# One decoder layer on eight cores: the instruction queues laid out anew by dependences, with TensorE's order kept

## The chip, the cores and the metric

The kernel runs on the 8 cores of one Trainium2 chip. Each core works on its own part of the tokens and none waits for another. The time is that of the slowest core, in microseconds, as the median of the runs. A core has five engines with a queue of instructions each: TensorE (PE, matrix products into PSUM), VectorE (DVE), ScalarE (ACT), GpSimd (POOL) and SyncE (SP). An engine takes its queue strictly in the order in which the program has laid it; an instruction that has to wait for a semaphore holds all that stands behind it. Loads and stores are issued from the queues of POOL, SP and ACT.

## The reference

A layer with two half-step SwiGLU blocks around a mixer of sliding-window attention and a short convolution, on 2 x 8192 tokens of 1024 channels:

```python
x = x + 0.5 * swiglu(rms_norm(x, ffn1_norm[l]), ffn1_w_gate[l], ffn1_w_up[l], ffn1_w_down[l])
h = rms_norm(x, mix_norm[l])
z = h @ w_in[l]
q, k, v, u, gate_b, gate_c = jnp.split(z, IN_SPLITS, axis=-1)
attn = sliding_window_sink_attention(q, k, v, attn_sinks[l], rel_bias_table)
conv = gate_b * causal_short_conv(gate_c * u, conv_w[l])
mixed = jnp.concatenate([rms_norm(attn, attn_out_norm[l]), rms_norm(conv, conv_out_norm[l])], axis=-1)
x = x + mixed @ w_out[l]
x = x + 0.5 * swiglu(rms_norm(x, ffn2_norm[l]), ffn2_w_gate[l], ffn2_w_up[l], ffn2_w_down[l])
return rms_norm(x, final_norm)
```

The attention has 8 query heads of 64 over 2 key/value heads, a window of 128 keys, a bias by distance and one sink per head in the denominator. The inner width of SwiGLU is 2816.

## The kernel before

**Tiling.** A core has 2048 tokens and takes them in two stages of 1024. A stage holds its tokens in two tiles t of 512 and goes through FFN1, the mixer and FFN2. All is bfloat16 with float32 sums; channels lie on the partitions.

**FFN.** The products of the gate, up and down matrices are made by a seven-product scheme on 2 x 2 blocks: VectorE first makes sums of weight quarters (`w_add`, L379) and of h quarters (L490) from the normalised rows (`h` by L482). TensorE's products of this kind are L583 and L595, its down products L813 and L850. ScalarE copies products out of PSUM (L511) and applies Silu (L517); VectorE joins them (L514, L525) and adds the result to x (L717). A norm is a product with ones (L470, L548) and Ln and Exp on ScalarE (L455, L457).

**Weights** come in six slots `w0` to `w5`, loaded by POOL in `w_issue` (L362): an entry is loaded when its slot is free. The first entry also waits for one of the loads of x (semaphore `xl5`). FFN entries (`wf`) have 512 KB, mixer entries (`wm`, here m0 to m8) 768 KB.

**Mixer.** After the projections of k, v and q come ten steps, one block of 128 queries each. A step has, in this order of recording: `att_A` of block s (scores S on TensorE, L1133; for each half the bias add on VectorE, L1137, and the exponential on ScalarE into `pT`, L1140), one or two conv units (products L983 and L1083, copies L1064 and L1077, L1069 and L1086 on VectorE), `att_C` of block s - 2 (transpose of `anb`, L1190, and a cast, L1194) and `att_B` of block s - 1: products with v (L1150), denominators (L1160), reciprocal (L1163), division (L1168), then Square, Ln and Exp on ScalarE (L1174, L1176, L1178) and the scaled rows `anb` (L1179). The scores of a step fill the four PSUM banks that the conv units use too, so the next conv unit waits until an exponential has read its bank.

**What sets the order.** The class `Sched` records each operation with what it reads and writes. Each engine's queue is the order in which the program recorded its operations; `op` derives the semaphore values to wait for from the last writer and the readers of each piece, and `emit` writes the queues out. So in each step VectorE's queue has the whole of `att_B` of one block ahead of the bias adds of the next.

Of the kernel before, what the change touches and what calls it, by code (L numbers as in the profile page):

```python
# [8 lines left out]
BF16 = mybir.dt.bfloat16  # L9
# [33 lines left out]
    return ffn_entries("1") + [("m", i) for i in range(NMIX)] + ffn_entries("2")  # L43


class Res:
    __slots__ = ("w", "r")

    def __init__(self):
        self.w = None  # L50
        self.r = {}


class Sched:
    ENG = ("pe", "act", "dve", "pool", "sp")

    def __init__(self, nc, es):
        self.nc = nc
        self.es = es
        self.engs = {}  # L60
        for name in self.ENG:
            sem = es.enter_context(nc.semaphore("s_" + name))
            self.engs[name] = dict(sem=sem, count=0, ops=[], waited={})
        self.res = {}

    def dma_sem(self, name):
        return dict(sem=self.es.enter_context(self.nc.semaphore(name)), count=0)

    def R(self, key):
        r = self.res.get(key)  # L70
        if r is None:
            r = self.res[key] = Res()
        return r

    def op(self, eng, fn, reads=(), writes=(), dma=None, extra=()):
        E = self.engs[eng]
# [5 lines left out]
        need = list(extra)  # L82
        for k in rk | wk:
            r = self.R(k)
            if r.w is not None:
                need.append(r.w)
        for k in wk:
            need.extend(self.R(k).r.values())
        if dma is not None:
            dma["count"] += 16  # L90
            tok = (dma["sem"], dma["count"], None)
        else:
            E["count"] += 1
            tok = (E["sem"], E["count"], eng)
        mx = {}
        for (sem, val, src) in need:
            if src == "pe" and eng == "pe" and dma is None:
                continue
            k = id(sem)
            if k not in mx or mx[k][1] < val:  # L100
                mx[k] = (sem, val)
        waits = []
        for k, (sem, val) in mx.items():
            if E["waited"].get(k, 0) >= val:
                continue
            E["waited"][k] = val
            waits.append((sem, val))
        E["ops"].append((waits, fn, tok))
        sid = id(tok[0])
        for k in rk:  # L110
            self.R(k).r[sid] = tok
        for k in wk:
            r = self.R(k)
            r.w = tok
            r.r = {}
        return tok

    def emit(self, block, final_waits=()):
        def runner(name):
            def body(e):  # L120
                for (waits, fn, tok) in self.engs[name]["ops"]:
                    for (sem, val) in waits:
                        e.wait_ge(sem, val)
                    inst = fn(e)
                    inst.then_inc(tok[0], 16 if tok[2] is None else 1)
                if name == "sp":
                    for (sem, val, _) in final_waits:
                        e.wait_ge(sem, val)
# [63 lines left out]
def build_program():  # L192
# [17 lines left out]
    with ExitStack() as es:  # L210
# [114 lines left out]
            return frozenset(("ps", i) for i in b)  # L325

        S = Sched(nc, es)
        wsem = [S.dma_sem("rg%d" % i) for i in range(NSLOT)]
        xsem = [S.dma_sem("xl%d" % i) for i in range(10)]
        osem = [S.dma_sem("os%d" % i) for i in range(8)]  # L330
# [965 lines left out]
        def load(dst, src, sem, wk, eng="sp", extra=()):  # L1296
            return S.op(eng, lambda e: e.dma_start(out=dst, in_=src), writes=[wk], dma=sem, extra=extra)
# [17 lines left out]

        def load_bias(st):
            eb, mk = MX[st]["eb"], MX[st]["mk"]
            at = [(S.engs["pe"]["sem"], S.engs["pe"]["count"], "pe")]
# [60 lines left out]
        for st in range(2):  # L1379
# [48 lines left out]
            if first:  # L1428
                def between2(j):
                    if j == 1:  # L1430
                        for t in range(2):
                            load(x1[:, t].rearrange("p a b -> p (a b)"), x_d[1, t], xsem[8 + t], x1.k(t), "sp",
                                 [(S.engs["pe"]["sem"], S.engs["pe"]["count"], "pe")])

                def pre_done(t):
                    def f(r):
# [150 lines left out]
```

## Time and profile before

| | |
|---|---|
| runs | 1267.04, 1268.57, 1267.45 us; median 1267.45 |
| profiled execution, slowest core | span 1264.2 us (cores 1254.6 to 1264.2) |
| outside the span, as the difference to the median | 3.25 us |
| busy | PE 1127.0 (89%), DVE 763.3 (60%), ACT 483.8 (38%), POOL 98.6 (8%) |
| chain that ended last | PE 75%, DVE 9%, issue 6%, DMA 4%, ACT 4% |

The profile comes from one execution and gives no time of its own but the span of its slowest core; the difference to the median is taken for what lies around it. A row of the time line gives the start and the length, then what the engine waited for ahead of it in brackets; "x8" means that eight instructions run on without a gap. Matmuls are pipelined and their ends are modelled. Line numbers are those of the kernel before; in the kernel after, the same code stands 198 lines further down (L1137 is L1335).

### The profile page before, as it was taken

To read this page: it belongs to the slowest core of one execution; us is meant where nothing else is said; L and a number is where in the kernel's file an instruction comes from. 1 tells how busy PE (TensorE), PEld (TensorE's weight loads), DVE (VectorE), ACT (ScalarE), POOL (GpSimd) and SP (SyncE) were. 2 spreads that over 40 slices of the span, in tenths; PEclk is the share of its full clock that TensorE was granted. 3 is DMA by queue.
4 is the path that set the end of the run, shared out by engine and by line. 5 is a ranking of instruction groups with operands and counts; after the bars stand their busy time and mean duration, and the time that the engine had idled before them with its cause. 6 is when DMAs were issued, how large, how long until landed. Compare 5 with 4: busy or idle time off the path is not lost.

```text
span 1264.2 us, 18047 instructions; the slowest of 8 cores (1254.6 to 1264.2 us)
## 1 busy us (share of the span) xinstructions
PE 1127.0 (89%) x5773; PEld 522.9 (41%) x5884; DVE 763.3 (60%) x1385; ACT 483.8 (38%) x827; POOL 98.6 (8%) x182
## 2 busy tenths in 40 slices
PE   4899999998568889999998999999956898999995
PEld 1445555544224334444443444444423343444442
DVE  3466658454434677767574787754544558666844
ACT  4244441223334354553415455212333444554212
POOL 1010000110000001101010010102000000101010
PEclk9999999999779999999999999999988899999998
DMA  8544336457102129546254555746811023445453
GB/s 183 112 71 93 72 63 142 80 91 137 19 1 34 34 51 216 97 88 104 47 95 86 116 118 133 146 107 109 152 18 17 17 51 63 80 92 93 79 92 133
DMA packets 36859, 111.63 MB, mean 88 GB/s; under 512 B 3616, under 2 KB 13984, under 8 KB 36000
## 3 DMA queue, kind: packets, MB, share of 16 engines
q0 software_dynamic: 31584, 88.62, 40.8%
q1 hardware_dynamic: 4752, 20.78, 4.7%
q10 hardware_dynamic: 432, 1.07, 0.3%
q8 instruction: 50, 0.82, 0.3%
q14 instruction: 41, 0.34, 0.1%
HBM read 190.67 MB, written 8.39 MB: 157 GB/s over the span
## 4 chain that ended last, share of the span: by engine, by line
PE 75%; DVE 9%; issue 6%; DMA 4%; ACT 4%; DVEq 0%; ACTq 0%; SPq 0%; POOL 0%; POOLq 0%
PE psall L583 36%; PE psall L850 14%; PE psall L983 9%; PE psall L1251 4%; PE psall L813 3%; PE psall L595 2%; DMA w_sb<-wf 2%; PE psall L548 2%; PE psall L706 2%; DMA w_sb<-wm 1%; DVE psall L1137 1%; DVE w_sb L379 1%; DMA x_sb<-xs 1%; ACT pT_sb L1140 1%; PE psall L1083 1%
## 5 line engine op out<-in xcount | busy, mean ns | idle before, releaser
L583 PE MATMUL psall<-hq_sb,w_sb 128*128 128x512 bf16 x1319 | 306.6, 380 | 10.8 <-DVE x_sb L717 2.1
L583 PE MATMUL psall<-ht_sb,w_sb 128*128 128x512 bf16 x983 | 229.8, 379 | 14.6 <-DVE w_sb L379 6.5
L583 PEld LDWEIGHTS psall<-hq_sb,w_sb 128*128 128x128 bf16 x1344 | 129.9, 98 | 174.2 <-issue 24.6
L379 DVE TENSOR_TENSOR w_sb<-w_sb 128x512 bf16<-128x512 bf16 (+1 forms) x480 | 185.4, 414 | 22.0 <-DMA w_sb<-wf 1.2
L514 DVE TENSOR_TENSOR u_sb<-psall,u_sb 128x512 f32<-128x512 f32 x168 | 115.7, 690 | 122.5 <-ACT u_sb L511 96.8
L362 POOL DMA_DIRECT2D w_sb<-wf x148 | 82.8, 560 | 1017.6 <-DVE a_sb L525 311.6
L983 PE MATMUL psall<-hq_sb,w_sb 128*128 128x512 bf16 x527 | 139.7, 421 | 23.1 <-ACT pT_sb L1140 16.9
L583 PEld LDWEIGHTS psall<-ht_sb,w_sb 128*128 128x128 bf16 x1008 | 95.9, 98 | 135.7 <-issue 26.6
L511 ACT ACTIVATE u_sb<-psall 128x512 f32<-128x512 f32 x168 | 100.3, 597 | 133.1 <-PE psall L583 125.0
L541 ACT ACTIVATE sq_sb<-x_sb 128x512 bf16<-128x512 f32 x112 | 68.0, 627 | 193.7 <-DVE x_sb L717 141.7
L850 PE MATMUL psall<-a_sb,w_sb 128*128 128x512 bf16 x514 | 120.4, 379 | 2.4 <-DVE x_sb L717 1.7
L717 DVE SCALAR_TENSOR_TENSOR x_sb<-psall,x_sb 128x512 f32<-128x512 f32 x88 | 60.1, 688 | 79.9 <-PE psall L850 79.9
L983 PEld LDWEIGHTS psall<-hq_sb,w_sb 128*128 128x128 bf16 x544 | 55.4, 106 | 99.9 <-issue 54.4
L482 DVE SCALAR_TENSOR_TENSOR hq_sb<-x_sb,gains_sb,rs_sb 128x512 bf16<-128x512 f32 x96 | 65.6, 745 | 49.1 <-ACT rs_sb L457 49.1
L850 PE MATMUL psall<-T_sb,w_sb 128*128 128x512 bf16 x390 | 93.2, 379 | 0.4
L517 ACT ACTIVATE u_sb<-u_sb 128x512 f32<-128x512 f32 x84 | 52.9, 630 | 82.8 <-DVE u_sb L514 81.6
L813 PE MATMUL psall<-a_sb,w_sb 128*128 128x512 bf16 x346 | 77.9, 379 | 0.4
L525 DVE TENSOR_TENSOR a_sb<-psall,sl_sb 128x512 bf16<-128x512 f32 x92 | 63.0, 684 | 25.1 <-ACT sl_sb L517 16.1
L850 PEld LDWEIGHTS psall<-a_sb,w_sb 128*128 128x128 bf16 x528 | 51.4, 98 | 63.5 <-issue 2.7
L511 ACT ACTIVATE psall<-psall 128x512 f32<-128x512 f32 x78 | 45.4, 582 | 70.1 <-PE psall L850 51.7
L517 ACT ACTIVATE sl_sb<-psall 128x512 f32<-128x512 f32 x92 | 54.7, 594 | 37.8 <-PE psall L583 24.1
L1251 PE MATMUL psall<-mix_sb,w_sb 128*128 128x512 bf16 x250 | 60.1, 379 | 2.4 <-DVE mix_sb L1110 2.1
(94 smaller groups left out, 858.6 us busy)
## 6 DMA issues: line engine op xcount, KB each, us to landing
w_sb<-wf POOLq DMA_DIRECT2D x128, 512.0 KB, 6.6
w_sb<-wm POOLq DMA_DIRECT2D x16, 768.0 KB, 15.0
outT<-x_sb SPq DMA_DIRECT2D x16, 512.0 KB, 3.5
w_sb<-wf POOLq DMA_DIRECT2D x20, 384.0 KB, 7.8
x_sb<-xs SPq DMA_DIRECT2D x2, 2048.0 KB, 20.6
x_sb<-xs SPq DMA_DIRECT2D x6, 512.0 KB, 14.5
eb_sb<-biasT SPq DMA_DIRECT2D x2, 1024.0 KB, 7.8
mk_sb<-maskT SPq DMA_DIRECT2D x2, 1024.0 KB, 12.4
```

The source lines that it names most:

```text
L362: S.op("pool", lambda e, o=o, src=src: e.dma_start(out=o, in_=src), writes=[kk], dma=wsem[n % NSLOT], extra=gates.get(n, ()))
L379: S.op("dve", lambda e: e.tensor_tensor(out=w[:, o, 0:c], in0=w[:, i0, 0:c], in1=w[:, i1, 0:c], op=op), reads=[w.k(i0, slice(0, c)), w.k(i ...
L482: S.op("dve", lambda e: e.scalar_tensor_tensor(out=h_ap(kc, t), in0=x_ap(x, kc, t), scalar=gains[:, gcol + kc:gcol + kc + 1], in1=r[:, 0:n ...
L511: S.op("act", lambda e: e.activation(out=o, in_=src, func=AF.Copy, scale=scale), reads=[sk], writes=[ok])
L514: S.op("dve", lambda e: e.tensor_tensor(out=o[:], in0=ps[b], in1=u[:], op=ALU.add), reads=[PB(b), u.k()], writes=[o.k()])
L517: S.op("act", lambda e: e.activation(out=o[:], in_=src, func=AF.Silu), reads=[sk], writes=[o.k()])
L541: S.op("act", lambda e, job=job, q=q: e.activation(out=q[:], in_=x_ap(job[0], job[1], job[2]), func=AF.Square), reads=[x_k(job[0], job[1], ...
L583: inst = e.matmul(ps[b], lhsT=w[:, wi, c * 128:(c + 1) * 128], rhs=h_op(which, c)[0], start=(start and c == 0), stop=(c == 3), skip_group_ ...
L813: inst = e.matmul(ps[b], lhsT=w[:, 2 * (o // 4) + fh, c * 128:(c + 1) * 128], rhs=A[:, j, 2 * fh + t, :], start=(j == 0 and fh == 0), stop ...
L850: inst = e.matmul(ps[b], lhsT=w[:, wi, c * 128:(c + 1) * 128], rhs=rhs(j), start=(start and jg == 0 and c == 0), stop=(jg == 2 and c == NJ ...
L983: inst = e.matmul(ps[bank][:, 0:n], lhsT=wf(kc), rhs=h_ap(kc, t, c0, c0 + n), start=(kc == 0), stop=(kc == 7))
L1251: inst = e.matmul(ps[b], lhsT=oc[o][0](kc), rhs=mix[:, kc, tsl(t)], start=(kc == 0), stop=(kc == 7))
```

## The change

The class that records the operations no longer lays the queues while it records. `op` now keeps each operation with the set of those that it must follow (`pre`): last writers, readers of what it overwrites, the previous load on the same semaphore, and explicit ones (`extra`, which were semaphore values). New is that a reader of a PSUM bank also follows earlier readers of it on other engines. Each operation of TensorE follows the one recorded ahead of it, so TensorE's order stays as it is.

A dummy engine (`Gauge`) reckons a duration for each operation from its shape. `arrange` then lays all queues: `run` goes through the operations in order of reckoned time and lets each engine take, among those that are ready within 150 ns, the one of lowest rank; ScalarE adds 3000 to the rank of one that needs another function table. Loads share one wire of 240 bytes per ns. After each of twelve passes `slack` ranks the operations by the latest time at which they could start, and the order of the best pass is kept. `emit` counts the semaphores along the new queues.

```diff
     def op(self, eng, fn, reads=(), writes=(), dma=None, extra=()):
...
+        pre = set(extra)
         for k in rk | wk:
...
+            if k in self.w:
+                pre.add(self.w[k])
         for k in wk:
...
+            pre.update(self.r.get(k, ()))
+        for k in rk:
+            if k[0] == "ps" if isinstance(k, tuple) else False:
+                pre.update(q for q in self.r.get(k, ()) if q.eng != eng)
+        if dma is not None and dma["prev"] is not None:
+            pre.add(dma["prev"])
+        if eng == "pe":
+            pre.add(self.last("pe"))
...
+    def run(self, rank, fixed=None):
...
+            t, e, cand = best
+            lim = t + self.WINDOW
+            pick, key = None, None
+            for o in cand:
+                if ready[o.n] <= lim:
+                    k = rank[o.n]
+                    if o.table is not None and o.table != table and e == "act":
+                        k += 3000.0
+                    if key is None or k < key:
+                        pick, key = o, k
...
+            if o.dma is not None:
+                wire = max(wire, end) + o.mark / self.RATE
+                done[o.n] = end = wire
...
+    def arrange(self, passes=12):
...
+        rank = [float(o.n) for o in self.ops]
+        best = None
+        for i in range(passes):
+            span, seq, begin, done = self.run(rank)
+            if best is None or span < best[0]:
+                best = (span, seq, begin, done)
+            rank = self.slack(span, seq, begin, done)
+        self.best = best
...
-        load(xh[:].rearrange("p a b -> p (a b)"), xh_d, su["xh"], xh.k(), "sp", [(wsem[1]["sem"], 16, None)])
+        load(xh[:].rearrange("p a b -> p (a b)"), xh_d, su["xh"], xh.k(), "sp", [wsem[1]["prev"]])
...
+        S.arrange()
         with nc.Block() as block:
             S.emit(block, list(last_out.values()))
```

What moves, at three places. VectorE in one of the middle steps of the first mixer, before:

```order
L1194 CAST mix_sb<-psall 128x4x128
L1160 TENSOR_TENSOR rden_sb<-psall,esink_sb 128x4 x2
L1163 RECIPROCAL rden_sb<-rden_sb 128x8
L1168 TENSOR_TENSOR atmp_sb<-psall,rden_sb 128x256 x2
L1179 SCALAR_TENSOR_TENSOR anb_sb<-atmp_sb,sm_sb,gattn_sb 128x512
L1137 TENSOR_TENSOR psall<-psall,B_sb 128x1024 x2
L1086 TENSOR_TENSOR conv_sb<-psall,bS_sb 128x512 x2
L1194 CAST mix_sb<-psall 128x4x128
```

VectorE in the same step, after (psall is PSUM, B_sb the bias):

```order
L1392 CAST mix_sb<-psall 128x4x128
L1358 TENSOR_TENSOR rden_sb<-psall,esink_sb 128x4 x2
L1335 TENSOR_TENSOR psall<-psall,B_sb 128x1024
L1361 RECIPROCAL rden_sb<-rden_sb 128x8
L1335 TENSOR_TENSOR psall<-psall,B_sb 128x1024
L1366 TENSOR_TENSOR atmp_sb<-psall,rden_sb 128x256 x2
L1284 TENSOR_TENSOR conv_sb<-psall,bS_sb 128x512
L1377 SCALAR_TENSOR_TENSOR anb_sb<-atmp_sb,sm_sb,gattn_sb 128x512
L1284 TENSOR_TENSOR conv_sb<-psall,bS_sb 128x512
L1392 CAST mix_sb<-psall 128x4x128
```

The two bias adds have moved from behind `anb` to behind the denominators and the reciprocal; ScalarE's exponentials (L1140) likewise stand ahead of its Square, Ln and Exp. It is so in the steps 2 to 7 of both mixers.

POOL at the start of the program, before:

```order
L1305 MEMSET ones_sb 128x128
L1306 MEMSET eps_sb 128x64
L362 DMA w0_sb<-wf 128x2048 [waits xl5]
L362 DMA w1_sb<-wf 128x2048
L362 DMA w2_sb<-wf 128x2048
L362 DMA w3_sb<-wf 128x2048
L362 DMA w4_sb<-wf 128x2048
L362 DMA w5_sb<-wf 128x2048
```

POOL at the start, after:

```order
L1503 MEMSET ones_sb 128x128
L1504 MEMSET eps_sb 128x64
L560 DMA w1_sb<-wf 128x2048
L560 DMA w2_sb<-wf 128x2048
L560 DMA w3_sb<-wf 128x2048
L560 DMA w4_sb<-wf 128x2048
L560 DMA w5_sb<-wf 128x2048
L560 DMA w0_sb<-wf 128x2048 [waits xl5]
```

The load that waits for x has moved from the head of the six to their end. At the entry of the first mixer the same queue had the loads m0 to m5 (into w1, w2, w3, w4, w5, w0) and then the memset of `vaug` (L994); now m3 (into w4) and the memset come first, then m0, m1, m2, m4, m5. The second mixer has the same.

ScalarE in the lead of FFN2 of the first stage, before:

```order
L511 ACTIVATE p1_0_sb<-psall 128x512
L511 ACTIVATE p1_1_sb<-psall 128x512
L455 ACTIVATE psall<-psall,eps_sb 128x512
L457 ACTIVATE rs0_sb<-psall 128x512
L511 ACTIVATE p1_2_sb<-psall 128x512
L511 ACTIVATE p1_3_sb<-psall 128x512
L517 ACTIVATE sl0_sb<-psall 128x512
L511 ACTIVATE p1_4_sb<-psall 128x512
L511 ACTIVATE p1_5_sb<-psall 128x512
L517 ACTIVATE sl1_sb<-psall 128x512
L511 ACTIVATE psall<-p1_0_sb 128x512
```

ScalarE at the same place, after:

```order
L709 ACTIVATE p1_0_sb<-psall 128x512
L709 ACTIVATE p1_1_sb<-psall 128x512
L715 ACTIVATE sl0_sb<-psall 128x512
L709 ACTIVATE psall<-p1_0_sb 128x512
L709 ACTIVATE p1_2_sb<-psall 128x512
L709 ACTIVATE p1_3_sb<-psall 128x512
L709 ACTIVATE psall<-p1_1_sb 128x512
L715 ACTIVATE sl1_sb<-psall 128x512
L709 ACTIVATE psall<-p1_2_sb 128x512
L653 ACTIVATE psall<-psall,eps_sb 128x512
L655 ACTIVATE rs0_sb<-psall 128x512
L709 ACTIVATE p1_4_sb<-psall 128x512
```

The Ln and Exp of tile 1's norm (L455 and L457 before, L653 and L655 after) have moved behind two Silus; in the second stage they stand behind three.

## Rows read from the trace of the kernel before

**Rows 1.** The page: busy time of the engines.
```profile
PE 1127.0 (89%) x5773; PEld 522.9 (41%) x5884; DVE 763.3 (60%) x1385; ACT 483.8 (38%) x827; POOL 98.6 (8%) x182
```
**Rows 2.** Windows: stretch, us, busy PE, PEld, DVE, ACT, POOL, PEclk, DMA share, GB/s.
```profile
312.00:405.00 93.00, 61.73 (x399) 29.03 (x406) 41.41 (x83) 29.35 (x60) 2.87 (x7) 0.80 0.14 23
...
482.00:584.00 102.00, 101.53 (x464) 46.01 (x472) 67.88 (x130) 50.88 (x85) 9.95 (x18) 1.00 0.60 125
```
**Rows 3.** TensorE's waits: what for, us in total, times, longest.
```profile
PE psall L983 <- ACT pT_sb L1140: 28.0, 7, 5.9
PE psall L1083 <- ACT pT_sb L1140: 25.3, 6, 4.6
```
**Rows 4.** Time line of one step of the first mixer, all engines.
```profile
340.62 0.61 PE L1133 MATMUL psall<-qT_sb,kT_sb 64*128 64x512 bf16 x4 [0.24 <-DVE cuT_sb L1069]
340.99 0.22 DVE L1160 TENSOR_TENSOR rden_sb<-psall,esink_sb 128x4 f32<-128x4 f32 x2
...
344.33 0.75 DVE L1179 SCALAR_TENSOR_TENSOR anb_sb<-atmp_sb,sm_sb,gattn_sb 128x512 bf16<-128x512 f32 x1 [1.60 <-ACT sm_sb L1178]
344.99 2.36 DVE L1137 TENSOR_TENSOR psall<-psall,B_sb 128x1024 f32<-128x1024 f32 x2
346.37 2.10 ACT L1140 ACTIVATE pT_sb<-psall 128x1024 bf16<-128x1024 f32 x2 [2.14 <-DVE psall L1137]
...
347.54 1.44 PE L1083 MATMUL psall<-cuT_sb,diag_sb 128*128 128x512 bf16 x3 [4.47 <-ACT pT_sb L1140]
...
348.77 3.62 PE L983 MATMUL psall<-hq_sb,w_sb 128*128 128x512 bf16 x8
```
**Rows 5.** Time line of TensorE at the end of that step.
```profile
352.89 0.39 PE L1190 MATMUL psall<-identb_sb,anb_sb 128*128 128x128 bf16 x4
...
353.69 0.79 PE L1133 MATMUL psall<-qT_sb,kT_sb 64*128 64x512 bf16 x4
```
**Rows 6.** Time line at the start: GpSimd's six issues, TensorE's first products.
```profile
18.35 3.32 POOL L362 DMA_DIRECT2D w_sb<-wf  x6 [17.00 <-DMA x_sb<-xs]
...
25.60 3.09 PE L595 MATMUL psall<-hq_sb,w_sb 128*128 128x512 bf16 x8
```
**Rows 7.** DMA issues at 18.4 and at 21.1 us: KB, us to landing.
```profile
w_sb<-wf POOLq DMA_DIRECT2D x1, 512.0 KB, 6.9
...
w_sb<-wf POOLq DMA_DIRECT2D x1, 512.0 KB, 23.5
```
**Rows 8.** Windows: weights alone, the stretch behind it, weights beside x.
```profile
20.00:30.00 10.00, 7.67 (x20) 2.08 (x21) 7.96 (x12) 7.14 (x12) 1.67 (x4) 1.00 0.92 131
30.00:75.00 45.00, 39.44 (x248) 21.37 (x251) 24.05 (x55) 13.73 (x29) 2.12 (x4) 0.96 0.58 108
475.00:502.00 27.00, 25.35 (x115) 11.16 (x117) 20.42 (x41) 13.10 (x23) 3.04 (x6) 1.00 0.92 224
```
**Rows 9.** Time line at the entry of the first mixer, TensorE and GpSimd.
```profile
261.14 3.62 PE L813 MATMUL psall<-a_sb,w_sb 128*128 128x512 bf16 x16
...
275.56 1.89 PE L983 MATMUL psall<-hq_sb,w_sb 128*128 128x512 bf16 x8 [1.73 <-DMA w_sb<-wm]
...
266.17 0.53 POOL L362 DMA_DIRECT2D w_sb<-wm  x1 [18.98 <-PE psall L850]
...
274.67 2.04 POOL L994 MEMSET vaug_sb<- 128x2304 bf16 x1
```
**Rows 10.** Time line in the lead of FFN2, first stage, ScalarE and TensorE.
```profile
447.37 0.66 ACT L455 ACTIVATE psall<-psall,eps_sb 128x512 f32<-128x512 f32 x1 [1.85 <-PE psall L548]
...
449.72 1.28 ACT L517 ACT_TABLE_LOAD   x1
451.01 0.60 ACT L517 ACTIVATE sl_sb<-psall 128x512 f32<-128x512 f32 x1
...
453.56 0.59 ACT L517 ACTIVATE sl_sb<-psall 128x512 f32<-128x512 f32 x1
...
457.72 1.89 PE L583 MATMUL psall<-ht_sb,w_sb 128*128 128x512 bf16 x8 [1.16 <-DVE ht_sb L490]
```

More of the change, by code:

```diff
@@ L54 @@
+class Op:
+    __slots__ = ("n", "eng", "fn", "pre", "dma", "busy", "tail", "table", "succ", "late", "at", "left", "ready", "mark", "count", "tagline", "rk", "wk")
 class Sched:
     ENG = ("pe", "act", "dve", "pool", "sp")
+    ISSUE = {"pool": 550.0, "sp": 60.0, "act": 60.0}
     def __init__(self, nc, es):
@@ L95, in op @@
[L95 to L109, printed above, removed]
+            pre.update(self.r.get(k, ()))
@@ new lines, in op @@
+        for k in rk:
[5 more added lines that the diff above has]
+            pre.add(self.last("pe"))
+        pre.discard(None)
+        o.pre = sorted(pre, key=lambda q: q.n)
+        g = Gauge()
+        g.psum = self.psum
+        fn(g)
+        o.busy, o.tail, o.table = g.busy, g.tail, g.table
@@ L110, in op @@
+        if dma is not None:
+            dma["prev"] = o
+            o.busy = self.ISSUE[eng]
+            o.tail = 2600.0
+            o.mark = g.bytes
         for k in rk:
-            self.R(k).r[sid] = tok
+            self.r.setdefault(k, set()).add(o)
         for k in wk:
[L113 to L118, printed above, removed]
+            self.w[k] = o
+            self.r[k] = set()
+        self.ops.append(o)
@@ new lines, in slack @@
+    def slack(self, span, seq, begin, done):
+        ops = self.ops
+        late = [span] * len(ops)
+        follow = {}
+        for e in self.ENG:
+            for a, b in zip(seq[e], seq[e][1:]):
+                follow[a.n] = b
+        for o in sorted(ops, key=lambda q: -begin[q.n]):
+            t = span - (done[o.n] - begin[o.n])
+            for s in o.succ:
+                t = min(t, late[s.n] - self.reach(o, s) - (done[o.n] - begin[o.n]))
+            if o.n in follow:
+                t = min(t, late[follow[o.n].n] - o.busy)
+            late[o.n] = t
+        return late
@@ new lines, in emit, with token @@
+    def emit(self, block, final=()):
+        seq = self.best[1]
+        counts = {}
+        for e in self.ENG:
+            n = 0
+            for o in seq[e]:
+                if o.dma is None:
+                    n += 1
+                    o.count = n
+                else:
+                    k = id(o.dma)
+                    counts[k] = counts.get(k, 0) + 16
+                    o.count = counts[k]
+        def token(o):
+            return (self.sems[o.eng] if o.dma is None else o.dma["sem"]), o.count
@@ L119, in runner, with wait @@
         def runner(name):
             def body(e):
-                for (waits, fn, tok) in self.engs[name]["ops"]:
-                    for (sem, val) in waits:
+                seen = {}
+                def wait(q):
+                    sem, val = token(q)
+                    if seen.get(id(sem), 0) < val:
+                        seen[id(sem)] = val
+                        return [(sem, val)]
+                    return []
+                for o in seq[name]:
+                    best = {}
+                    for q in o.pre:
+                        if q.dma is None and q.eng == "pe" and name == "pe" and o.dma is None:
+                            continue
+                        sem, val = token(q)
+                        if seen.get(id(sem), 0) < val and (id(sem) not in best or best[id(sem)][1] < val):
+                            best[id(sem)] = (sem, val)
+                    for k, (sem, val) in best.items():
+                        seen[k] = val
```

164 lines of the change are left out of this document (132 added, 32 removed).

## The prediction

> **What bounds the kernel now.** I read the page's first two parts first. TensorE is busy for 1127.0 us, 89% of the span [rows 1], so the time can fall only where TensorE waits or runs at its lower clock. The windows by stretch say where that is [rows 2]: in the steady FFN (482 to 584 us) TensorE is busy 101.53 of 102 us at a granted clock of 1.00, and no order on the other engines can gain there. In the mixer (312 to 405 us) it is busy 61.73 of 93 us at a mean clock of 0.80, between the two levels 1.2 and 2.4 GHz, and VectorE only 41.41: no engine is full, so the stretch is bound by a chain of waits. The table of TensorE's waits names the chain [rows 3]: two lines stand at the top, both wait for pT_sb, the exponentials of the scores, together 28.0 + 25.3 = 53.3 us in 13 waits.
>
> One of these steps in order of time [rows 4]: the scores S are multiplied at 340.62; the denominators of the block before are added at 340.99; VectorE then follows that block to its end, anb_sb at 344.33, which itself waited for ScalarE's Square, Ln and Exp; only then come the two bias adds of the new scores (344.99, 2.36 us for both), then the two exponentials (346.37, 2.10 us for both). TensorE resumes at 347.54 after 4.47 us of idling. The scores were there at 341.23; the adds waited 3.8 us for an order in a queue and not for data. The eight matmuls at 348.77 take 3.62 us, where eight of the same line and shape take 1.89 [rows 9]: after such waits TensorE runs at the lower clock.
>
> **Part 1, the mixer steps.** In the new queue the first add stands behind the denominators and the second behind the reciprocal. Add 1 may then begin at 340.99 + 0.22 = 341.21, or when the scores are complete at 341.23, and takes 2.36/2 = 1.18; the exponential takes 1.05, with some 0.1 us of hand-over on either side; TensorE resumes near 343.7 instead of 347.54, a gain of 3.8. Some wait stays, 4.47 - 3.8 = 0.7. Over 13 waits that is 53.3 - 13 x 0.7 = 44 us.
> What is late next: anb_sb, now behind both adds. It starts 2.36 later, at 346.7, and ends at 347.5, or 6.8 us after S. The transpose of anb (352.89) and with it the next S (353.69, 0.80 behind it [rows 5]) cannot come earlier than that, so a step has a floor of 6.8 + 0.2 + 0.8 = 7.8 us against 13.07 now (340.62 to 353.69). Between the resume and the transpose lie now 352.89 - 347.54 = 5.35 us of TensorE, at the lower clock. If the clock stays low the step becomes 3.1 + 5.35 + 0.8 = 9.2, if it rises fully the floor holds, 7.8: the gain of this step is 3.8 to 5.3. Not all 13 have that much work left behind the wait, so where they run into the floor they give back 0.5 to 1 each, some 8. I take 44 - 8 + 6 (half of what the clock could return in some eight of these steps, 1.5 each) = **-42 us** for both mixers; bounds -30 (five of the seven steps of each run into the floor at the low clock) and -55 (nothing waits and the clock rises).
>
> **Part 2, the start.** GpSimd now issues w1 to w5 at once and w0, which TensorE needs first, last, still behind the load of x that it waited for (17.00 us of idling, then six issues from 18.35 [rows 6]). These loads land in the order of their issue: the first 6.9 us after 18.35, at 25.3, the sixth 23.5 after 21.1, at 44.6 [rows 7], about (44.6 - 25.3)/5 = 3.9 us each. In the new order w0 stands behind five, and they now run beside x. How fast both go together, the trace shows at another place [rows 8]: weights and x in one stretch move at 224 GB/s, weights alone (20 to 30 us) at 131. x is eight loads and w six of 0.52 MB, 7.3 MB: at 224 GB/s 33 us from the first issue, w0 at 35; if the last two or three w's run alone at 131 GB/s, 4 to 5 us more, near 39; at the worst 44.6, as the sixth now. I take 39. TensorE begins its first products at 25.60 now [rows 6] and would at 39.3: 13.7 later. It gets part of that back, since between 30 and 75 us it is now idle for 45 - 39.44 = 5.6 us [rows 8], on work that will be long done: I take 4. Net **+9**, bounds +3 and +17. What hides the move of the other small loads (ident, gattn, the halo) is this same delay.
>
> **Part 3, entry of the mixers.** The load of the weights m3 and the 2.04 us memset of vaug_sb, behind which GpSimd's queue stands, come ahead of m0, the first that TensorE needs. The slot of m3 comes free with the first sixteen matmuls of L813, at 261.14 + 3.62 = 264.8; then 0.53 of issue and 2.04 of memset: m0 is issued at 267.4 instead of 266.17 [rows 9]. It has 768 KB ahead of it in its queue, at the 3.9 us per 512 KB of part 2 some 5.8 us, of which 264.8 to 267.4 is a head start: 1.2 later in issue plus up to 3.2. TensorE already waits 1.73 us for m0 at 275.56, so all of it shows. I take +3 for each of the two mixers, **+6**; bounds +2 (issue alone) and +10.
>
> **Part 4, lead of FFN2.** The norm of tile 1 (L455, at 447.37) stood ahead of the first Silu; now it stands behind the second, which ends at 453.56 + 0.59 = 454.15 [rows 10]. Its h rows follow it, so they come 454.2 - 447.4 = 6.8 later. TensorE already waits for these sums at 457.72, for 1.16, and again behind it, so it has no slack; but the weight adds that stand in this stretch are moved out of it, which gives 2 to 4 back. I take +3 for each stage, **+6**; bounds 0 and +12. Ln and Exp on one side and Silu on the other use different tables, so this order loads tables twice more at each lead, four more in all.
> A load takes 1.28 us, from 449.72, and the Silu behind it starts at 451.01 [rows 10]: nothing else is lost. The Trainium skill ("ScalarE: Activation LUTs", What ACT_TABLE_LOAD costs) adds to the same 1283 ns a drain of 1380 ns at every switch; this trace shows none. By the row four loads are 5.1 us of ScalarE, by the page 10.6, and by it the sum below would end 5.5 us later, near 1251.
>
> **The rest.** The order of TensorE is the same. In the steady FFN and the down products the queues move by a few places, TensorE runs at its full rate there [rows 2], and VectorE has a third of its time free: 0, bounds -2 and +3. The added waits between readers of one PSUM bank lie on pairs that TensorE's products already part: 0.
>
> **Sum.** -42 + 9 + 6 + 6 = -21 us. The profiled execution spans 1264.2 us; the median is 1267.45, so 3.25 lie outside the span and stay: 1267.45 - 21 = **1246 us**.
>
> **Rivals.**
> (a) *More comes back* (1225): the clock rises in all steps and w0 lands at 35: -52 + 5 + 4 + 2 = -41. For it: the steps would have no wait over 1 us left. Against it: the conv units in them still wait for ScalarE's copies.
> (b) *The chain only moves* (1266, no change): anb_sb becomes the new last wait in every step and the clock stays low; the steps gain 1.6 each in 13, -21, and the other terms are +21. For it: anb_sb is the last link of the new chain as it was one of the old. Against it: its floor of 7.8 us, and the 9.2 at the low clock, lie 4 to 5 us under the step of 13.07.
> (c) *Slower* (1280): a queue with a fixed order is blocked by its head. Several weight adds (L379) stand now inside the mixers' steps; each waits for a load issued a few us earlier. If the mixer runs ahead of the loads, VectorE stands still with the bias adds behind it. A load takes 6.9 us at the head of its queue [rows 7]; with 1.2 of it covered by the work ahead in the queue and three such places in each mixer that is 6 x 5.7 = 34 lost, 1246 + 34 = 1280. It decides from the point at which these stops pass 21 us in all, 3.5 us each. For it: the order comes from reckoned times, not from measured ones. Against it: there is only one load in flight in these steps, and the DMA engines are busy for 0.14 of the stretch [rows 2].
> (d) *It does nothing* (1267): what the order says is not what ends the waits, for instance because the exponentials wait for something else. Against it: the row at 344.33 shows the adds starting with the end of anb_sb.
>
> **How the numbers follow.** Forecast, near -21: 0.57. (a) 0.16. (b) 0.10, half of it within 0.2% of 1267.45 (2.5 us, about what a measurement of this kernel can tell from no change), a quarter on either side. (c) 0.13. (d) 0.04. Of the forecast's own spread a few per cent end above 1265. Faster: 0.57 + 0.16 + 0.03, less 0.01 = 0.75; within 0.2%: 0.05 + 0.04 = 0.09; slower: 0.13 + 0.02 + 0.01 = 0.16. The range takes the bounds: the mixers' -55 to -30 with the middle of the others gives -34 to -9, the start's +3 to +17 gives -27 to -13, the rest -29 to -11. Taken together, and with (a) and half of (b) inside: 1222 to 1270.
>
> **What would show it.** Right: L983 and L1083 no longer at the head of TensorE's waits, with under 1.5 us each; S to S 8 to 9.5 us in the steps that take 13 now; the clock of that stretch above 0.9; L595's first matmul between 35 and 44 us; TensorE's wait for the mixer's first weights at 4 to 6 us instead of 1.73; four table loads more than now. Wrong: if TensorE's first products start before 30 us, part 2 falls; if VectorE's waits list a weight load in the mixers, (c) is at work; if the waits for pT_sb are there with their old length, (d).

## The result, and the profile after

The changed kernel takes 1256.65 us against 1267.45 us in the runs beside it; the ratio is 0.9914, with a 95% interval from 0.9898 to 0.9931. It is faster, by 11 us or 0.9%, where 21 us were forecast: the sign and the range were right, the size was half. (Times here and below are medians of the runs that were not disturbed; a disturbed run of the kernel before took 1348 us.)

The page of the kernel after: span, busy time, granted clock in 40 slices.

```profile
span 1255.1 us, 17999 instructions; the slowest of 8 cores (1237.3 to 1255.1 us)
...
PE 1123.6 (90%) x5773; PEld 521.8 (42%) x5884; DVE 751.1 (60%) x1385; ACT 489.0 (39%) x831; POOL 99.7 (8%) x182
...
PEclk9999999898988999999998999999898998999998
```

Before, four cores lay near 1263 us and four near 1256; now four lie near 1254 and four near 1239. So the four slower cores, which set the time, gained 9 us and the four faster ones 17. TensorE's waits in the kernel after (what for, us in total, times, longest), to be held against [rows 3]:

```profile
PE psall L668 <- ACT hq_sb L649: 30.0, 6, 8.7
PE psall L1388 <- DVE anb_sb L1377: 15.3, 7, 3.2
PE psall L781 <- DVE ht_sb L688: 11.2, 3, 7.1
PE psall L1181 <- DMA w_sb<-wm: 9.1, 2, 4.9
...
PE psall L1181 <- ACT pT_sb L1338: 4.9, 5, 2.3
PE psall L1048 <- DVE x_sb L915: 4.3, 1, 4.3
...
PE psall L1281 <- ACT pT_sb L1338: 3.2, 6, 0.8
```

The two waits for `pT_sb` have shrunk from 53.3 to 4.9 + 3.2 = 8.1 us. New at the head are `anb_sb` (15.3), the sums `ht_sb` (11.2), the mixers' first weights (9.1) and one addition to x (4.3); the norm at the start (L668, the former L470) grew as well.

One mixer step, the one that answers to [rows 4, 5], in order of time:

```profile
360.97 0.61 PE L1331 MATMUL psall<-qT_sb,kT_sb 64*128 64x512 bf16 x4 [0.24 <-DVE cuT_sb L1267]
361.33 0.22 DVE L1358 TENSOR_TENSOR rden_sb<-psall,esink_sb 128x4 f32<-128x4 f32 x2
361.47 1.23 DVE L1335 TENSOR_TENSOR psall<-psall,B_sb 128x1024 f32<-128x1024 f32 x1
...
362.79 1.02 ACT L1338 ACTIVATE pT_sb<-psall 128x1024 bf16<-128x1024 f32 x1 [3.81 <-DVE rden_sb L1361]
...
363.96 0.81 PE L1281 MATMUL psall<-cuT_sb,diag_sb 128*128 128x512 bf16 x3 [0.55 <-ACT pT_sb L1338]
...
366.61 0.75 DVE L1377 SCALAR_TENSOR_TENSOR anb_sb<-atmp_sb,sm_sb,gattn_sb 128x512 bf16<-128x512 f32 x1 [1.04 <-ACT sm_sb L1376]
...
367.62 0.38 PE L1388 MATMUL psall<-identb_sb,anb_sb 128*128 128x128 bf16 x4 [0.48 <-DVE anb_sb L1377]
...
368.42 0.61 PE L1331 MATMUL psall<-qT_sb,kT_sb 64*128 64x512 bf16 x4
```

TensorE resumes 2.99 us after S (before 6.92), anb ends 6.4 us after S (forecast 6.8), and from S to S it is 7.45 us, where the same step took 13.07. Not all twelve steps have this order: in three of them (denominators at 347.9, 930.9 and 955.4 us) the first add stands behind the reciprocal and the second behind the division.

Both traces hold records of the same 5773 matmuls in the same order, so each can be found in both. The shift of one against the other, slowest core against slowest core, is the account of the whole change:

| instruction of TensorE | before | after | shift | since the row above |
|---|---|---|---|---|
| first product with weights (L595) | 25.60 | 41.26 | +15.65 | +15.7 |
| first down product (L850) | 203.69 | 216.36 | +12.67 | -3.0 |
| last product of FFN1 (L813) | 273.23 | 293.25 | +20.02 | **+7.4** |
| first product of mixer 1 (L983) | 275.56 | 298.75 | +23.19 | +3.2 |
| first scores (L1133) | 297.85 | 323.42 | +25.57 | +2.4 |
| last scores | 382.31 | 386.18 | +3.87 | **-21.7** |
| first product of FFN2 | 441.96 | 446.42 | +4.46 | +0.6 |
| its first down product | 592.07 | 596.45 | +4.38 | -0.1 |
| first down product, stage 2 | 812.45 | 817.60 | +5.15 | +0.8 |
| first product of mixer 2 | 879.14 | 885.62 | +6.48 | +1.3 |
| first scores | 900.57 | 909.50 | +8.93 | +2.5 |
| last scores | 975.77 | 964.41 | -11.36 | **-20.3** |
| first product of FFN2, stage 2 | 1035.71 | 1023.77 | -11.94 | -0.6 |
| its first down product | 1185.54 | 1177.22 | -8.32 | +3.6 |
| last matmul | 1253.73 | 1244.45 | -9.28 | -1.0 |

The mixers give 42.0 us, and 33 are lost elsewhere. The +7.4 ahead of the first mixer was in no part of the prediction. Its rows, the time line of the kernel after in the first down products:

```profile
222.44 1.02 DVE L577 TENSOR_TENSOR w_sb<-w_sb 128x512 bf16<-128x512 bf16 x3
...
230.76 1.48 DVE L577 TENSOR_TENSOR w_sb<-w_sb 128x512 bf16<-128x512 bf16 x3 [6.45 <-DMA w_sb<-wf]
232.16 1.28 DVE L915 SCALAR_TENSOR_TENSOR x_sb<-psall,x_sb 128x512 f32<-128x512 f32 x2
232.99 3.57 PE L1048 MATMUL psall<-a_sb,w_sb 128*128 128x512 bf16 x8 [4.31 <-DVE x_sb L915]
```

VectorE stands for 6.45 us before three weight sums whose load has not landed. Behind them in its queue stand the additions to x that free TensorE's PSUM banks, and TensorE stops for 4.31 us, then runs eight matmuls in 3.57 us, at the lower clock (granted 0.50 from 232.99 to 236.40 us). The load is issued beside the mask and takes twice the median of its kind (6.7 us). DMA issues at 216.8 us, KB each and us to landing:

```profile
mk_sb<-maskT SPq DMA_DIRECT2D x1, 1024.0 KB, 13.7
w_sb<-wf POOLq DMA_DIRECT2D x1, 512.0 KB, 13.8
```

The load is not later than it was. The kernel before issued it at 204.18 us, beside the same mask, and it took 13.5 us; what differed is the place of its sum, behind an addition to x:

```profile
w_sb<-wf POOLq DMA_DIRECT2D x1, 512.0 KB, 13.5
```
```profile
216.13 0.69 DVE L717 SCALAR_TENSOR_TENSOR x_sb<-psall,x_sb 128x512 f32<-128x512 f32 x1 [1.22 <-PE psall L850]
...
217.72 0.42 DVE L379 TENSOR_TENSOR w_sb<-w_sb 128x512 bf16<-128x512 bf16 x1 [0.64 <-DMA w_sb<-wf]
```

On core 1 of the changed kernel the load takes 10.7 us, VectorE waits 3.32 us at this place instead of 6.45, and the shift is +1.3 instead of +7.4. All eight cores divide in this way: from the first down product to the last product of FFN1 the four slower ones take 76.9 to 77.3 us and the four faster ones 70.6 to 71.1.

### The profile page after: what moved, and what is told of

Same layout as the page of the kernel before. It is cut to its first block, busy times and chain, and to the rows that moved or that the text cites. A ratio compares the mean times of both kernels' runs of the same rounds, so it can differ in the third digit from the quotient of the medians.

```text
span 1255.1 us, 17999 instructions; the slowest of 8 cores (1237.3 to 1255.1 us)
## 1 busy us (share of the span) xinstructions
PE 1123.6 (90%) x5773; PEld 521.8 (42%) x5884; DVE 751.1 (60%) x1385; ACT 489.0 (39%) x831; POOL 99.7 (8%) x182
## 4 chain that ended last, share of the span: by engine, by line
PE 77%; DVE 7%; DMA 7%; issue 5%; ACT 4%; SPq 0%; DVEq 0%; ACTq 0%; POOL 0%; POOLq 0%
PE psall L781 39%; PE psall L1048 15%; PE psall L1181 9%; PE psall L1011 3%; DMA identf_sb<-ident 3%; PE psall L1449 3%; DMA w_sb<-wf 2%; DMA w_sb<-wm 2%; PE psall L793 2%; DVE hq_sb L680 2%; PE psall L904 2%; PE psall L746 2%; ACT pT_sb L1338 1%; DVE w_sb L577 1%; PE psall L1220 1%
## 5 line engine op out<-in xcount | busy, mean ns | idle before, releaser
L781 PE MATMUL psall<-hq_sb,w_sb 128*128 128x512 bf16 x1319 | 307.0, 381 | 13.5 <-DMA w_sb<-wf 6.3
L781 PE MATMUL psall<-ht_sb,w_sb 128*128 128x512 bf16 x983 | 230.9, 382 | 12.6 <-DVE ht_sb L688 11.2
L577 DVE TENSOR_TENSOR w_sb<-w_sb 128x512 bf16<-128x512 bf16 (+1 forms) x480 | 181.8, 413 | 60.1 <-DMA w_sb<-wf 34.3
L1181 PE MATMUL psall<-hq_sb,w_sb 128*128 128x512 bf16 x527 | 134.5, 410 | 14.5 <-DMA w_sb<-wm 9.1
L1048 PE MATMUL psall<-a_sb,w_sb 128*128 128x512 bf16 x514 | 123.1, 385 | 5.0 <-DVE x_sb L915 4.3
L1181 PEld LDWEIGHTS psall<-hq_sb,w_sb 128*128 128x128 bf16 x544 | 54.3, 104 | 87.1 <-issue 37.9
L1011 PE MATMUL psall<-a_sb,w_sb 128*128 128x512 bf16 x346 | 77.9, 379 | 0.4
L715 ACT ACTIVATE sl_sb<-psall 128x512 f32<-128x512 f32 x92 | 54.8, 595 | 41.6 <-PE psall L781 25.4
## 6 DMA issues: line engine op xcount, KB each, us to landing
x_sb<-xs SPq DMA_DIRECT2D x6, 512.0 KB, 20.3
```

What stands on the lines that cost most here:

```text
L577: S.op("dve", lambda e: e.tensor_tensor(out=w[:, o, 0:c], in0=w[:, i0, 0:c], in1=w[:, i1, 0:c], op=op), reads=[w.k(i0, slice(0, c)), w.k(i ...
L715: S.op("act", lambda e: e.activation(out=o[:], in_=src, func=AF.Silu), reads=[sk], writes=[o.k()])
L781: inst = e.matmul(ps[b], lhsT=w[:, wi, c * 128:(c + 1) * 128], rhs=h_op(which, c)[0], start=(start and c == 0), stop=(c == 3), skip_group_ ...
L1011: inst = e.matmul(ps[b], lhsT=w[:, 2 * (o // 4) + fh, c * 128:(c + 1) * 128], rhs=A[:, j, 2 * fh + t, :], start=(j == 0 and fh == 0), stop ...
L1048: inst = e.matmul(ps[b], lhsT=w[:, wi, c * 128:(c + 1) * 128], rhs=rhs(j), start=(start and jg == 0 and c == 0), stop=(jg == 2 and c == NJ ...
L1181: inst = e.matmul(ps[bank][:, 0:n], lhsT=wf(kc), rhs=h_ap(kc, t, c0, c0 + n), start=(kc == 0), stop=(kc == 7))
```

## The experiments

Each changes the queues that `arrange` has laid, or lays others in their place; all were timed beside the kernel before, whose median was between 1267.2 and 1267.6 in these runs. Numbers such as 624 are those of operations in their recorded order.

**w0 first.**

```diff
         self.best = best
+        pool = self.best[1]["pool"]
+        loads = [o for o in pool if o.dma is not None]
+        w0 = min(loads, key=lambda o: o.n)
+        pool.remove(w0)
+        pool.insert(pool.index(loads[0]), w0)
```

> The changed kernel with one move: the load of w0 stands first of the six at the start again, as in the kernel before; all else stays. Theory (the start costs 12.7 us, the shift of TensorE's products in the trace from 80 to 200 us): 1256.7 - 12.7 = 1244, and TensorE's first product with weights near 25.6 us instead of 41.3. Rival (the late start is absorbed later, since the weights that wait in their slots spare stalls): the gain stays under 5 us, 1252 or more.

Measured: 1248.6 us (ratio 0.986, 0.9845 to 0.9876). The first product is back at 25.62, but then comes a stall of 9.06 us. TensorE at the start in this kernel, and VectorE behind it:

```profile
45.30 7.78 PE L798 MATMUL psall<-hq_sb,w_sb 128*128 128x512 bf16 x24 [9.06 <-DVE a_sb L728]
```
```profile
40.87 1.48 DVE L582 TENSOR_TENSOR w_sb<-w_sb 128x512 bf16<-128x512 bf16 x3 [3.19 <-DMA w_sb<-wf]
...
43.07 1.48 DVE L582 TENSOR_TENSOR w_sb<-w_sb 128x512 bf16<-128x512 bf16 x3 [0.71 <-DMA w_sb<-wf]
44.47 1.28 DVE L728 TENSOR_TENSOR a_sb<-psall,sl_sb 128x512 bf16<-128x512 f32 x2
```

So of the 12.7 us that are left of the start by the first down product, the load's place costs 8.6; 4.1 stay. VectorE's queue has six weight sums, which wait for loads, ahead of the first products that free TensorE's banks; the run with all undone, below, has these sums back in their recorded places, and there the 4.1 are gone. In the changed kernel the late w0 covers this.

**The recorded order.**

```diff
-        self.best = best
+        self.best = (0.0, {e: [o for o in self.ops if o.eng == e] for e in self.ENG})
```

> The new class, but every queue in the order in which the operations were recorded: the order of the kernel before, with the new waits between readers of a PSUM bank. Theory (the whole result lies in the order): 1267.5 as the kernel before, within 2 us. Rival (the new waits or the other way of counting semaphores cost or save by themselves): it differs by over 3 us.

Measured: 1266.36, ratio 0.9997 (0.9987 to 1.0008). The new class and its waits cost nothing; all that follows is order.

**The mixers alone.**

```diff
+                    if lb >= 2:
+                        S.place[add.n] = (behind[lb - 2][jc], 1)
+                        S.place[ex.n] = (behind[lb - 2][0], jc + 1)
...
+                behind[lb] = (d_.n, r_.n)
...
-        self.best = best
+        self.best = (0.0, {e: sorted((o for o in self.ops if o.eng == e), key=lambda o: self.place.get(o.n, (o.n, 0)))
+                           for e in self.ENG})
```

(`add` and `ex` are the bias add and the exponential of `att_A`, `d_` and `r_` the denominators and the reciprocal of `att_B`.)

> The recorded order, and only the mixers' steps 2 to 7 changed: the two bias adds of a block stand behind the denominators and the reciprocal of the block before, its exponentials ahead of Square, Ln and Exp. Theory (the shifts in the trace: 20.9 us in the first mixer, 20.6 in the second, and losses elsewhere of some 32): 1267.5 - 41.5 = 1226. Rival (the mixers gain only because TensorE comes late to them and the loads are further ahead): 1240 or more.

Measured: 1222.18, ratio 0.9649 (0.9628 to 0.967), a gain of 45 us. The shifts in its trace are -21.4 and -21.0 us in the two mixers, as in the changed kernel, and under 1 us elsewhere but for the end of the second mixer, behind its last scores (-1.8). The gain of the mixers does not depend on what the late start had loaded ahead. Its waits at the head:

```profile
PE psall L1396 <- DVE anb_sb L1385: 11.7, 5, 2.6
...
PE psall L1183 <- DVE psall L1337: 5.8, 3, 2.3
...
PE psall L1283 <- ACT pT_sb L1340: 2.9, 5, 1.0
...
PE psall L1183 <- ACT pT_sb L1340: 2.6, 4, 0.8
```

**The additions to x first.**

```diff
         self.best = best
+        dve = self.best[1]["dve"]
+        head = [o for o in dve if o.n in (624, 630, 631)]
+        for o in head:
+            dve.remove(o)
+        at = [o.n for o in dve].index(625) + 1
+        dve[at:at] = head
```

> The changed kernel with one move on VectorE, in the first down products: three weight sums (L577) that stand ahead of three additions to x (L915) stand behind them again. Theory (the weight sums wait 6.45 us for a load that lands late beside the bias loads, and hold the additions that TensorE waits for; 7.35 us on the slowest core, 1.3 on the odd ones): 1256.7 - 6 = 1251, and the spread of the cores goes from 17.8 to about 12 us. Rival (the load itself is what TensorE waits for next): 1255 or more.

Measured: 1251.95 (0.9884, 0.9865 to 0.9903). The stall in the down products is gone (the shift there is 0.0 instead of +7.4), and TensorE's wait for `x_sb` is no longer in the list. The span of the profiled execution is 6.4 us shorter, the median of the runs 4.7. Half of the expectation falls: the cores still part, 1232.0 to 1248.7, so this stall alone does not part them.

**GpSimd's queue as recorded.**

```diff
         self.best = best
+        self.best[1]["pool"].sort(key=lambda o: o.n)
```

> The changed kernel with GpSimd's whole queue in its recorded order: w0 first at the start, m0 first at both mixers' entries, the memset of vaug behind the loads; the other queues stay. Theory (the entries cost 5.5 and 3.8 us in the trace because m0 stands behind m3 and the memset in GpSimd's queue): 1248.6 of the kernel with w0 alone moved, less 9.3 = 1239. Rival (VectorE's products for the bias, which moved ahead of the casts of v, hold the entries): 1247 or more.

Measured: 1240.98 (0.9787, 0.9769 to 0.9804), 7.6 us under the kernel with w0 alone moved. The entries' shifts fall from +5.6 and +3.8 to +2.1 and -1.5. GpSimd's order was the cause; VectorE's products for the bias, which this run leaves where the change put them, were not. What m3 and what the memset cost was not parted. Of the first entry's 5.6, 2.4 came behind the wait, in projections that run at the lower clock: eight matmuls of L1181 take 3.57 us in the changed kernel:

```profile
298.75 3.57 PE L1181 MATMUL psall<-hq_sb,w_sb 128*128 128x512 bf16 x8 [4.90 <-DMA w_sb<-wm]
```

**Only VectorE's half of the mixer change.** As the mixers alone, without the line for `ex`.

> The recorded order, with VectorE's bias adds moved in the mixers' steps 2 to 7 as in the kernel with the mixers alone, but ScalarE's exponentials left behind Square, Ln and Exp. Theory (both queues hold the chain: the exponentials now wait for Square, which waits for the division behind both adds; TensorE resumes 6.4 us after S instead of 6.9): 13 x 0.5 = 7 us under the kernel before, 1260. Rival (VectorE's order is all that counts): 1222, as with both.

Measured: 1260.67 (0.9951, 0.9936 to 0.9967), as the theory had it to a microsecond. Its waits:

```profile
PE psall L1183 <- ACT pT_sb L1340: 26.7, 7, 5.5
PE psall L1283 <- ACT pT_sb L1340: 22.5, 6, 4.1
```

Together 49.2 us in 13 waits, before 53.3: ScalarE's queue then holds the exponentials behind Square, Ln and Exp, which wait for VectorE's division. VectorE's queue alone does not give the gain.

**Interleaved.**

```diff
-                        S.place[ex.n] = (behind[lb - 2][0], jc + 1)
+                        S.place[ex.n] = (behind[lb - 2][2 * jc], 1)
...
-                behind[lb] = (d_.n, r_.n)
+                behind[lb] = (r_.n, n_.n, e_.n)
```

(`n_` is the division, `e_` the last Exp of the row's norm.)

> The recorded order with the mixers' steps laid in a third way: VectorE takes denominators, reciprocal, add 1, division, add 2, anb; ScalarE exponential 1, Square, Ln, Exp, exponential 2. Theory (the new floor of a step is anb, 6.8 us after S with both adds and both exponentials ahead of it; here it comes 1.6 us earlier): TensorE's 11.7 us of waits for anb fall to 3 or less, 1222 - 8 = 1214. Rival (the second exponential, 1 us later, holds the next conv unit for as much): 1222 within 3.

Measured: 1217.8 (0.961, 0.9595 to 0.9626). Between the two: 4.4 us less than with the mixers alone. Its waits show both theory and rival at work:

```profile
PE psall L1183 <- ACT pT_sb L1340: 9.4, 7, 2.6
...
PE psall L1396 <- DVE anb_sb L1385: 5.6, 5, 1.3
PE psall L1283 <- ACT pT_sb L1340: 5.3, 6, 1.2
```

`anb_sb` fell from 11.7 to 5.6, so it was part of the floor; `pT_sb` rose from 5.5 to 14.7, but the wait for VectorE's add, 5.8 before, left the head of the list.

**The norm early, then both queues of the leads.** First ScalarE alone, then also VectorE:

```diff
         self.best = best
+        act = self.best[1]["act"]
+        for first, behind in ((1220, 1215), (3041, 3036)):
+            norm = [o for o in act if o.n in (first, first + 1)]
+            for o in norm:
+                act.remove(o)
+            at = [o.n for o in act].index(behind) + 1
+            act[at:at] = norm
```
```diff
+        dve = self.best[1]["dve"]
+        for lead in (set(range(1228, 1252)) | {1284}, set(range(3049, 3073)) | {3105}):
+            at = [i for i, o in enumerate(dve) if o.n in lead]
+            for i, o in zip(at, sorted((dve[i] for i in at), key=lambda o: o.n)):
+                dve[i] = o
```

> The changed kernel with the Ln and Exp of tile 1's norm moved back behind the first two copies at the lead of FFN2 in both stages. Theory (the late norm costs 3.6 us in the second stage's lead and nothing in the first, by the shifts of TensorE's products): 1253, and TensorE's waits for ht_sb fall from 11.2 to under 5 us. Rival (in the lead the weight sums or the table loads are the limit, which the move does not change): 1255.5 or more.

Measured: 1256.51, no change, and ScalarE's table loads are 11 again instead of 15. VectorE in the second stage's lead of this kernel:

```profile
1038.05 0.69 DVE L730 TENSOR_TENSOR a_sb<-psall,sl_sb 128x512 bf16<-128x512 f32 x1 [2.71 <-PE psall L788]
1038.66 3.39 DVE L687 SCALAR_TENSOR_TENSOR hq_sb<-x_sb,gains_sb,rs_sb 128x512 bf16<-128x512 f32 x5
```

The norm is ready earlier, yet the rows of h begin at 1038.66, in the changed kernel at 1038.65: now they stand behind a product that waits for TensorE. My theory had named one of two queues that hold these rows.

> The changed kernel with both queues of the FFN2 leads mended: ScalarE's Ln and Exp of tile 1's norm behind the first two copies, and VectorE's rows of h for tile 1 and their sums ahead of the products with Silu, as recorded. Theory (with ScalarE's move alone the rows of h still began at 1038.66 us, behind a product on VectorE that waits for TensorE, so both queues hold the lead): 1256.5 - 3.8 = 1253. Rival (the lead is bound by the weight sums or the table loads): 1256 or more.

Measured: 1252.97 (0.989, 0.9872 to 0.9907), the expected time, but not from the expected place. From FFN2's first product to its first down product the second stage takes 152.0 to 153.6 us over the eight cores; it took 153.3 to 153.7 in the changed kernel and 149.8 to 150.0 before. In the first stage it takes 148.2 to 148.6, where it took 150.0 to 152.1 in the changed kernel and 150.1 before. So the gain lies in the first stage, where the theory saw no loss, most of the +3.6 of the second stage stays, and the agreement of the time is luck. TensorE no longer waits there for the sums `ht_sb` but for ScalarE's copies:

```profile
1034.73 1.71 PE L793 MATMUL psall<-hq_sb,w_sb 128*128 128x512 bf16 x4 [2.02 <-ACT p_sb L721]
1038.79 1.86 PE L793 MATMUL psall<-hq_sb,w_sb 128*128 128x512 bf16 x4 [2.35 <-ACT p_sb L721]
```

What makes the second stage's lead longer stays open.

**All undone.** The changed kernel with GpSimd as recorded, the additions first, both queues of the leads, and `dve[:52]` sorted as recorded.

> The changed kernel with every move undone that a run or the trace has shown to cost: GpSimd's queue as recorded, the three additions to x ahead of the weight sums, both queues of the leads, and VectorE's first 52 instructions as recorded. Theory (the account of TensorE's shifts is complete): 1241.0 - 3.9 (start) - 6.4 (down products) - 3.8 (lead) = 1227, near the kernel with the mixers alone at 1222. Rival (a loss is left that the account has not named, or the losses cover one another): 1233 or more.

Measured: 1230.53 (0.971, 0.9692 to 0.9728), between the two. The start is whole again (shift -0.5 at the first down product) and so are the down products. Most of what is left stands in the lead of FFN1 of the second stage, +5.9 between the down products of the one stage and the next; the lead of FFN2 in that stage still has +2.2. TensorE in the lead of FFN1, and VectorE and ScalarE ahead of its second wait:

```profile
642.57 1.87 PE L801 MATMUL psall<-hq_sb,w_sb 128*128 128x512 bf16 x4 [3.11 <-DMA w_sb<-wf]
...
651.59 3.44 PE L801 MATMUL psall<-hq_sb,w_sb 128*128 128x512 bf16 x8 [7.15 <-ACT p_sb L729]
```
```profile
649.21 0.42 DVE L597 TENSOR_TENSOR w_sb<-w_sb 128x512 bf16<-128x512 bf16 x1 [11.83 <-DMA w_sb<-wf]
649.55 0.68 DVE L935 SCALAR_TENSOR_TENSOR x_sb<-psall,x_sb 128x512 f32<-128x512 f32 x1
650.33 0.63 ACT L759 ACTIVATE sq_sb<-x_sb 128x512 bf16<-128x512 f32 x1 [12.22 <-DVE x_sb L935]
```

TensorE waits for ScalarE's copies, but the chain begins on VectorE: a weight sum stands 11.83 us for its load, behind it stands an addition to x, ScalarE's Square waits for that addition, and the copies stand behind the Square. It is the pattern of the first down products at another place, in queues that I had left as the change laid them; in the changed kernel this lead cost only 0.8 on the slowest core. Moving this sum was not tried. So the account of the losses is not complete, and they are not independent: undone in part, the queues fit each other worse.

**The add ahead of the reciprocal.**

```diff
-                behind[lb] = (r_.n, n_.n, e_.n)
+                behind[lb] = (d_.n, n_.n, e_.n)
```

> The interleaved order of the mixers' steps, with bias add 1 ahead of the reciprocal. Theory (TensorE's waits for the first exponential grew by about 0.2 us each when the reciprocal came ahead of the add; seven to nine of them): 1217.8 - 2 = 1216. Rival (the reciprocal fits beside the hand-over of the denominators): 1218, no change.

Measured: 1215.37 (0.9597, 0.958 to 0.9614), the fastest of all, 41 us under the changed kernel. Its gain over the one with the reciprocal first is not clear: that one's runs took 1217.01 to 1219.65 us, these 1215.25 to 1217.13, and the intervals of the two ratios overlap.

**The weight sums early.** In the interleaved kernel:

```diff
+        early = {1167: (1256, 1257, 1261, 1260), 1204: (1269, 1287, 1293, 1288, 1294, 1297, 1306, 1298),
+                 2988: (3077, 3078, 3082, 3081), 3025: (3090, 3108, 3114, 3109, 3115, 3118, 3127, 3119)}
+        for n, sums in early.items():
+            for k, m in enumerate(sums):
+                self.place[m] = (n, k + 1)
```

> The interleaved order of the mixers' steps, and of the rest only this: twelve weight sums of each FFN2 lead stand on VectorE among the additions of the product behind the mixer, near where the changed kernel has them. Theory (TensorE waits 7.3 us for weight sums, mostly in these leads, and has no wait for them in the changed kernel): 1217.8 - 5 = 1213. Rival (the rows of h are late as well and the lead is as long): 1217 or more.

Measured: 1222.59, 5 us slower, and the waits for weight sums are as they were:

```profile
PE psall L753 <- ACT sq_sb L746: 10.1, 5, 3.4
...
PE psall L788 <- DVE w_sb L584: 7.3, 8, 1.4
```

The theory falls: the sums that TensorE waits for are others, later in the lead (as at 1027.76, 1.21 us). Moved among the additions to x, these held the squares behind those (`sq_sb`, 7.7 before the move).

## Why the prediction was half right

| part | forecast | measured (shift of TensorE) |
|---|---|---|
| 1, mixer steps | -42, -55 to -30 | -42.0 (-21.7 and -20.3); alone -45 in time |
| 2, start | +9, +3 to +17 | +12.7 |
| 3, entries | +6, +2 to +10 | +9.4 (+5.6 and +3.8) |
| 4, leads of FFN2 | +6, 0 to +12 | +3.5 (-0.1 and +3.6) |
| the rest | 0, -2 to +3 | +7.4 in the first down products, -0.2 elsewhere |
| sum | -21 | -9.3 by the traces, -11 by the medians |

- **Part 1 held** in its links: the resume near 3 us behind S, `anb_sb` as the next late thing, a floor of 7.8 (measured 7.45), a clock that comes back in part: 0.87 in the answering window (339 to 403 us) against 0.80, short of the 0.9 that I had named as a sign. VectorE alone gives 7 us, both queues 45. That the size fits to the microsecond is luck, as the windows from the first scores to the last show, two of before and two of after (stretch, us, busy PE and the others, PEclk, DMA share, GB/s):

```profile
297.85:382.31 84.46, 56.23 (x342) 25.24 (x347) 35.86 (x63) 27.44 (x50) 2.12 (x4) 0.78 0.20 37
900.57:975.77 75.20, 50.89 (x293) 22.43 (x299) 35.51 (x60) 26.83 (x46) 2.11 (x4) 0.86 0.23 42
```
```profile
323.42:386.18 62.76, 49.21 (x342) 22.81 (x347) 36.40 (x67) 26.76 (x49) 2.12 (x4) 0.89 0.21 37
909.50:964.41 54.91, 44.58 (x294) 20.18 (x299) 36.42 (x64) 25.72 (x46) 2.11 (x4) 0.97 0.25 43
```

TensorE's idle time falls from 52.5 to 23.9 us, by 29 where I had 44 - 8 = 36, and its busy time for the same matmuls from 107.1 to 93.8, by 13 where I had 6 for the clock. The two errors cancel.
- **Part 2 was mis-sized by 3.7.** w0 landed 15.6 us after its issue at 25.4, so at 41.0 and not 39. The 4 us that I let it win back were 3.0. The run with w0 first shows what I had put at nothing: VectorE's moved sums would have cost 4.1 by themselves. The issue of w0 in the changed kernel:

```profile
25.40 0.53 POOL L560 DMA_DIRECT2D w_sb<-wf  x1 [21.00 <-DMA x_sb<-xs]
```

- **Part 3 was mis-sized by 3.4.** I priced the wait, 3; it was 3.2 at the first entry. I left out that TensorE comes out of a wait of 4.9 us at the lower clock, which cost 2.4 more in the projections. At the second entry it was 1.3 and 2.5.
- **Part 4** was 2.5 too high; on the slowest core nothing was lost in the first stage. Its cause was not shown: with ScalarE's queue mended, which I named, the time stayed, and with VectorE's mended too most of the second stage's +3.6 was still there.
- **The step that failed is the line "The rest: 0".** I set the down products to nothing because TensorE runs there at its full rate [rows 2]. That row (482 to 584 us) does not even cover them; in the trace before TensorE is busy for 69.17 of 69.54 us from the first down product to the last product of FFN1, at a granted clock of 1.00. So what I read from it holds there too, but it shows only that TensorE does not wait there with the old queues; it says nothing on what a weight sum does that is put ahead of an addition to x. The mechanism was in the text, as rival (c), a queue blocked by its head, with a price of 5.7 us for each place; but I placed it in the mixers, where VectorE's waits list no load, and not where bias and mask are loaded beside the weights. It cost 7.4 there on the slowest core and, hidden beneath the late w0, 4.1 at the start. On the four faster cores it cost little at this place (their down products take 1 to 2 us longer than before), and their gain of 17 us is not far from the forecast; but the time is that of the slowest.
- **The rivals.** (b) and (d) fell with the waits for `pT_sb`; (a) fell too, although with the mixers alone its 1225 was reached; (c), in the mixers, did not happen. The table loads rose by four, as worked out (15 at 1283 ns each); no drain showed beside them (a copy ends at 455.28 us, the load runs from 455.30 to 456.58, Ln starts at 456.59). The run with ScalarE's queue mended alone has four loads less and was no faster, so as far as this run tells, their price is not on TensorE's path.

## What to carry to other kernels

The losses that runs traced here (w0 last, m3 and the memset first, weight sums ahead of additions to x) have one form: an instruction that is not yet needed, or whose load is not there yet, stands ahead of one that is needed, in a queue that does not pass it. Look for the two or three chains that hold the bound engine and move their links by hand, in every queue that the chain passes (one of two gave 7 of 45 us); leave the rest as it is. Where an engine shows no wait, ask what stands behind each instruction that the change puts into the queues which feed it.

## What was not expected of the hardware

The same load at the same place lands at different times on the eight cores. Beside the bias and mask loads the load of the weights took 13.8 us on core 0 and 10.7 on core 1, VectorE waited for it 6.45 us and 3.32, and with this order the gap between the four slower and the four faster cores grew from some 7 to some 15 us. Which four are slow changes from execution to execution of one kernel: 0, 2, 4 and 6 in the profiled one of the changed kernel, 1, 3, 5 and 7 in another. In three executions of the changed kernel it is one core of each pair 0-1, 2-3, 4-5 and 6-7, behind its neighbour by 12 to 17 us; why is open. A wait of 4.9 us for a load at the mixer's entry was followed by eight matmuls at 0.45 us each instead of 0.24, and by the first scores TensorE had lost 2.4 us more, half of the wait's length again.
